# A GpSimd transfer that adds, and fewer sum operations, in the seven-product steps of the output blocks

### What does this kernel compute?

```python
mix = jnp.concatenate([y_m, y_a], axis=-1).astype(x.dtype)
x = x + mix @ w_out
return _rmsnorm(x, final_norm_gain)
```

### Which lines change?

The six quads of each of the three output block pairs get functions of their own. Called by tile (h, k), block h and row tile k, the four raw weight tiles of a quad are 00, 01 (first ring step) and 10, 11 (second). GpSimd, once both steps are loaded, issues a transfer from SBUF to SBUF that adds tile 00 into tile 10, in place. From that sum u1 the tile's own split serves as a weight sum's split. VectorE makes u2 = 11 - u1 (512 wide) and, in one operation of 1024, the other two sums, 00 + u2 and 01 + u2. ScalarE rounds all three sums in one operation of 1536, and VectorE makes their low parts in one of 1536. The first slot's low part now comes ahead of the sums. The signs of u1 and u2 differ from the sums before, and so the epilogue subtracts in two places. Before, a quad had seven VectorE and four ScalarE operations; now it has five and three, and one transfer of 256 KB. The seven products keep their number and come in another order.

```diff
+            def out_seven(w, r, shared_free):
+                ...
+                if first:
+                    for sem_, value in shared_free:
+                        pe.wait_ge(sem_, value)
+                pe.wait_ge(b_lo_done, n + 1)
+                passes(shared[P1][:, :], x_tile(0, 0), w_tile(0, 0), first, final)
+                into_own(0, 0, x_tile(0, 1), w_tile(0, 1)).then_inc(pe_used, 1)
+                pe.wait_ge(lo_done, w.start + (r + 2))
+                passes(shared[P5][:, :], x_sum(S1), w_tile(1, 0), first, final)
+                into_own(1, 0, x_sum(S4), w_tile(1, 1)).then_inc(pe_used, 1)
+                pe.wait_ge(u_lo, n + 1)
+                passes(shared[P6][:, :], x_sum(S2), w_sum(0), first, final)
+                passes(shared[P7][:, :], x_sum(S3), w_sum(1), first, final)
+                into_own(0, 1, x_tile(1, 1), w_sum(2)).then_inc(t_used, 1)
@@ scalar
+            def split_out_seven(w, r):
+                q, n = w.start + r, nth_out(w, r)
+                s = r % RING
+                sum_hi, _, sum_raw = w.t
+                act.wait_ge(pe_used, q - RING + 1)
+                act.wait_ge(w_loaded[s], loads(w, r))
+                cols = slice(2 * s * BW, (2 * s + 2) * BW)
+                act.activation(w_hi[:, cols], w_raw[:, cols], ACT.Copy).then_inc(hi_done, 1)
+                act.wait_ge(pe_used, q - RING + 2)
+                act.wait_ge(w_loaded[s + 1], loads(w, r))
+                act.wait_ge(u1_in[n % 2], n // 2 * 16 + 16)
+                cols = slice((2 * s + 2) * BW, (2 * s + 4) * BW)
+                act.activation(w_hi[:, cols], w_raw[:, cols], ACT.Copy).then_inc(hi_done, 1)
+                act.wait_ge(lo_done, q + 1)
+                act.wait_ge(t_used, w.before(r))
+                act.activation(sum_hi[:, 0:3 * BW], sum_raw[:, :], ACT.Copy).then_inc(u_hi, 1)
@@ vector
+            def lo_out_seven(w, r):
+                ...
+                dve.wait_ge(hi_done, q + 1)
+                pair_lo(0).then_inc(b_lo_done, 1)
+                dve.wait_ge(w_loaded[s + 1], loads(w, r))
+                dve.wait_ge(u1_in[n % 2], n // 2 * 16 + 16)
+                if n:
+                    dve.wait_ge(u_lo, n)
+                else:
+                    dve.wait_ge(t24_lo, w.before(r))
+                dve.tensor_tensor(sum_raw[:, 0:BW], tile(1, 1), tile(1, 0), ALU.subtract
+                                  ).then_inc(u2_done, 1)
+                dve.wait_ge(u2_done, n + 1)
+                dve.wait_ge(w_loaded[s], loads(w, r))
+                dve.tensor_tensor(sum_raw[:, BW:].rearrange("p (i c) -> p i c", i=2),
+                                  w_raw[:, 2 * s * BW:(2 * s + 2) * BW].rearrange(
+                                      "p (i c) -> p i c", i=2),
+                                  sum_raw[:, 0:BW].unsqueeze(1).broadcast_to([P, 2, BW]), ALU.add
+                                  ).then_inc(lo_done, 1)
+                dve.wait_ge(hi_done, q + 2)
+                pair_lo(1).then_inc(lo_done, 1)
+                dve.wait_ge(u_hi, n + 1)
+                dve.wait_ge(lo_done, q + 2)
+                dve.tensor_tensor(sum_lo[:, 0:3 * BW], sum_raw[:, :], sum_hi[:, 0:3 * BW].bitcast(F32),
+                                  ALU.subtract).then_inc(u_lo, 1)
@@ vector, the block pairs' epilogue
-                    dve.tensor_tensor(u, x[P6][:, :], x1_copy[:, :], ALU.add).then_inc(two_sums_done, 1)
+                    dve.tensor_tensor(u, x[P6][:, :], x1_copy[:, :], ALU.subtract
+                                      ).then_inc(two_sums_done, 1)
...
-                    for h in (1, 0):
-                        last = dve.tensor_tensor(res[:, 1, out_cols(p, h)], w, xres[:, h, 1, :], ALU.add)
+                    for h, op in ((1, ALU.add), (0, ALU.subtract)):
+                        last = dve.tensor_tensor(res[:, 1, out_cols(p, h)], xres[:, h, 1, :], w, op)
@@ gpsimd
+            def first_sum(w, r):
+                s, n = r % RING, nth_out(w, r)
+                for h in range(2):
+                    pool.wait_ge(w_loaded[s + h], loads(w, r))
+                if n > 1:
+                    pool.wait_ge(u1_in[n % 2], n // 2 * 16)
+                pool.dma_start(w_raw[:, (2 * s + 2) * BW:(2 * s + 3) * BW],
+                               w_raw[:, 2 * s * BW:(2 * s + 1) * BW], accum_op=ALU.add
+                               ).then_inc(u1_in[n % 2], 16)
```

More of the change, by code:

```diff
@@ L594, in hybrid_layer @@
         t_used = sem("t_used")
+        u1_in = [sem("u1_in0"), sem("u1_in1")]
+        u2_done = sem("u2_done")
+        b_lo_done = sem("b_lo_done")
+        u_hi = sem("u_hi")
+        u_lo = sem("u_lo")
         x1_copied = sem("x1_copied")
@@ L623, in loads, with nth_out @@
             return w.start * (LOADED // RING) + LOADED * (r // RING + 1)
+        def nth_out(w, r):
+            return w.before(r) - out_two(0).base
         def two_step(r):
@@ L1034, in two, with x_tile, x_sum, w_tile @@
                         seven(w, r, shared_free, sums_free, own_free)
+            def out_seven(w, r, shared_free):
+                s, c, n = r % RING, w.steps[r][0], nth_out(w, r)
+                own, shared = w.own, w.shared
+                first, final = w.within(r) == 0, w.within(r) + 1 == w.quads
+                (sum_hi, sum_lo), (weights_hi, weights_lo, _) = w.s, w.t
+                def x_tile(t, k):
+                    return [m[:, 2 * c + k, t * P:(t + 1) * P] for m in (lhs_hi, lhs_lo)]
+                def x_sum(f):
+                    return [m[:, f, SEVEN.index(c), :] for m in (sum_hi, sum_lo)]
+                def w_tile(h, k):
+                    cols = slice((2 * (s + h) + k) * BW, (2 * (s + h) + k + 1) * BW)
+                    return w_hi[:, cols], w_lo[:, cols]
+                def w_sum(i):
+                    return [m[:, i * BW:(i + 1) * BW] for m in (weights_hi, weights_lo)]
+                def into_own(h, t, a, b):
+                    return passes(own[h][t][:, :], a, b, w.opens(r, h, t), w.closes(r, h, t))
+                if first:
[11 more added lines that the diff above has]
+                into_own(0, 1, x_tile(1, 1), w_sum(2)).then_inc(t_used, 1)
+            def out_two_products(w, shared_free):
+                for r, (c, h) in enumerate(w.steps):
+                    if not w.few(r):
+                        eight(w, r)
+                    elif h == 0:
+                        out_seven(w, r, shared_free)
             pe.wait_ge(pre_dve, 10)
@@ L1214, in _ @@
                     pe.wait_ge(acc1_free, B_OUT)
-                    two(out_two(p), ((out0_free, 1), (out1_free, 1)))
+                    out_two_products(out_two(p), ((out0_free, 1), (out1_free, 1)))
                 else:
                     pe.wait_ge(seven_free, out_two(p).index)
-                    two(out_two(p), ((eight_free, p),))
+                    out_two_products(out_two(p), ((eight_free, p),))
             pe.wait_ge(seven_free, out_two(TWOS).index)
@@ L1742, in _ @@
                 elif w.steps[i][1] == 0:
-                    split_seven(w, i)
+                    split_out_seven(w, i)
             act.wait_ge(sq_done, N_OUT - 1)
@@ L2076, in lo_seven, with tile, pair_lo @@
                                   ALU.subtract).then_inc(t24_lo, 1)
+            def lo_out_seven(w, r):
+                q, n = w.start + r, nth_out(w, r)
+                s = r % RING
+                sum_hi, sum_lo, sum_raw = w.t
+                def tile(h, k):
+                    return w_raw[:, (2 * (s + h) + k) * BW:(2 * (s + h) + k + 1) * BW]
+                def pair_lo(h):
+                    cols = slice(2 * (s + h) * BW, (2 * (s + h) + 2) * BW)
+                    return dve.tensor_tensor(w_lo[:, cols], w_raw[:, cols], w_hi[:, cols].bitcast(F32),
+                                             ALU.subtract)
+                dve.wait_ge(hi_done, q + 1)
[21 more added lines that the diff above has]
+                                  ALU.subtract).then_inc(u_lo, 1)
             def shared_products(w, into, part):
@@ L2466, in _ @@
                 elif w.steps[i][1] == 0:
-                    lo_seven(w, i)
+                    lo_out_seven(w, i)
             def final_sum(t):
@@ L2545, in _ @@
             head(HEADS_M - 1)
+            def first_sum(w, r):
[7 more added lines that the diff above has]
+                               ).then_inc(u1_in[n % 2], 16)
+            for r in range(TWOS * TWO_STEPS):
+                w, i = two_step(r)
+                if w.few(i) and w.steps[i][1] == 0:
+                    first_sum(w, i)
             for t in range(TT):
```

### What did one profiled run look like?

One profiled execution on the slowest core, in us unless ns is written; L12 is line 12 of the kernel. 1 busy time (PEld: TensorE's weight loads), 2 busy tenths in 40 slices (PEclk: granted clock), 3 DMA queues, 4 the chain that ended last, 5 costly groups with the idle time before them and its releaser, 6 DMA issues.

```text
span 1743.6 us, 23455 instructions
## 1 busy us (share of the span) xinstructions
PE 1731.7 (99%) x8000; PEld 1438.6 (83%) x8000; DVE 1314.3 (75%) x1679; ACT 947.6 (54%) x1318; POOL 20.1 (1%) x33
## 2 busy tenths in 40 slices
PE   9999999999999999999999999999999999999997
PEld 7888888888888888888888888888888888888886
DVE  7557786576675656667888888788888988888876
ACT  7545554555565555544555555555555565464553
POOL 0000000000000000000000000000000000000000
PEclk9999999999999999999999999999999999999999
DMA  9657656545455454555656665666466656666674
GB/s 384 241 175 240 207 201 219 182 162 187 157 169 174 164 181 160 176 174 202 221 185 209 206 216 180 215 207 214 171 219 214 208 192 209 217 223 208 218 264 182
DMA packets 98325, 354.59 MB, mean 203 GB/s; under 512 B 10688, under 2 KB 11200, under 8 KB 97472
## 3 DMA queue, kind: packets, MB, share of 16 engines
q1 hardware_dynamic: 94480, 336.96, 56.8%
q10 hardware_dynamic: 3760, 16.52, 2.6%
HBM read 347.67 MB, written 5.77 MB: 203 GB/s over the span
## 4 chain that ended last, share of the span: by engine, by line
PE 99%; DMA 0%; DVE 0%; ACT 0%; DVEq 0%; POOLq 0%; issue 0%; SPq 0%; POOL 0%; ACTq 0%
PE acc_a L728 13%; PE acc_a L730 13%; PE acc_a L729 13%; PE acc_b L728 12%; PE acc_b L730 12%; PE acc_b L729 12%; PE bank_xy L730 3%; PE bank_xy L728 3%; PE bank_xy L729 3%; PE bank_z L730 2%; PE bank_z L728 2%; PE bank_z L729 2%; PE bank_v L730 1%; PE bank_v L729 1%; PE bank_v L728 1%; PE bank_z L1072 1%
## 5 line engine op out<-in xcount | busy, mean ns | idle before, releaser
L1782 DVE TENSOR_TENSOR w_split<-w_raw,w_split 128x1024 fp32r<-128x1024 f32 x495 | 600.0, 1223 | 262.6 <-ACT w_split L1260 252.3
L1260 ACT ACTIVATE w_split<-w_raw 128x1024 fp32r<-128x1024 f32 x494 | 518.5, 1056 | 369.3 <-PE acc_b L730 176.8
L728 PE MATMUL acc_a<-w_split,lhs_hi 128*128 128x512 f32 x968 | 379.4, 392 | 0.0
L730 PE MATMUL acc_a<-w_split,lhs_lo 128*128 128x512 f32 x968 | 377.2, 390 | 0.0
L729 PE MATMUL acc_a<-w_split,lhs_hi 128*128 128x512 f32 x968 | 377.2, 390 | 0.0
L728 PE MATMUL acc_b<-w_split,lhs_hi 128*128 128x512 f32 x890 | 348.4, 391 | 0.0
L730 PE MATMUL acc_b<-w_split,lhs_lo 128*128 128x512 f32 x890 | 346.7, 390 | 0.0
L729 PE MATMUL acc_b<-w_split,lhs_hi 128*128 128x512 f32 x890 | 346.5, 389 | 0.0
L730 PEld LDWEIGHTS acc_a<-w_split,lhs_lo 128*128 128x128 f32 x968 | 181.7, 188 | 38.5
L728 PEld LDWEIGHTS acc_a<-w_split,lhs_hi 128*128 128x128 f32 x968 | 181.8, 188 | 35.4 <-DVE w_split L1782 1.1
L729 PEld LDWEIGHTS acc_a<-w_split,lhs_hi 128*128 128x128 f32 x968 | 181.8, 188 | 33.9
(11 more groups left out here) (457 smaller groups left out, 2159.6 us busy)
## 6 DMA issues: line engine op xcount, KB each, us to landing
w_raw<-in_w_all SPq DMA_DIRECT2D x614, 512.0 KB
m_s_lo<-s_lo_kept ACTq DMA_DIRECT2D x4, 1536.0 KB, 7.2
wide<-in_x SPq DMA_DIRECT2D x8, 512.0 KB, 10.5
xres<-in_x ACTq DMA_DIRECT2D x8, 512.0 KB, 5.4
out_y<-wide SPq DMA_DIRECT2D x8, 512.0 KB, 3.6
gained_x<-in_x_cols_first SPq DMA_DIRECT2D x6, 512.0 KB, 7.7
toe<-in_toe_bias ACTq DMA_DIRECT2D x4, 512.0 KB, 5.1
gain_f<-in_final_norm_gain ACTq DMA_DIRECT2D x1, 2048.0 KB, 10.5
```

Source lines behind the costliest of these rows:

```text
L728: pe.matmul(dst, a[0], b[0], start=start, stop=False)
L730: return pe.matmul(dst, a[1], b[0], start=False, stop=stop)
L1260: act.activation(w_hi[:, cols], w_raw[:, cols], ACT.Copy).then_inc(hi_done, 1)
L1782: dve.tensor_tensor(w_lo[:, cols], w_raw[:, cols], w_hi[:, cols].bitcast(F32), ALU.subtract).then_inc(lo_done, 1)
```

### What were the times without the change?

| what | before |
|---|---|
| time, median of 3 runs | 1745.38 us |
| span of the profiled execution | 1743.6 us |
| TensorE busy | 1731.7 us, 99% |
| VectorE busy | 1314.3 us, 75% |
| ScalarE busy | 947.6 us, 54% |
| GpSimd busy | 20.1 us, 1% |
| weight loads, share of the 16 DMA engines | 56.8% |
| mean granted TensorE clock | 0.998 |

### What was predicted before the run?

TensorE was taken to bound the output blocks; a 7.4 us loop plus a 3.5 us transfer, against its 10.2 us period and a 3.6 us lead, summed to 0 change: 1746.0 us forecast, between 1744.6 and 1763.0.

### What happened to the run time?

Run time went up by 3.8%.

The changed kernel takes 1813.15 us (median of 4, 1809.04 to 1814.12) for 1745.41 us before: a ratio of 1.0385, 95% interval 1.0371 to 1.0399, or 67.7 us more. The forecast was 1746.0 us in a range up to 1763.0. It is slower by far, and by the mechanism that the forecast named as its other side (there with 1760 us): a slot of the weight ring that comes free too late.

A forecast was written before the change was run, and what follows sets the result against it.

The forecast's parts named there:

- its other side: Output block pairs: transfer takes 4.5 us, each quad loses 1.7 us, 4.9 us per pair after the lead; 1760 us; slower 0.41.
- Nothing can be gained: Output blocks: TensorE is busy throughout and its product count unchanged, so less VectorE and ScalarE work only changes their lead.
- The loop and TensorE's period: Second ring slot: load, transfer, difference, sum, low part, next load take 7.4 us plus the transfer, against TensorE's 10.2 us.
- The transfer: GpSimd's adding transfer in each quad: 3 to 4 us expected; up to 2.8 us costs nothing, at 3.5 us the sum is 0.
- The second slot's load: Weight ring's second slot: its next load taken as 4.0 us, where the first slot's took 3.4 us.
- its worst case: Adding transfer with signal, descriptors and queueing: 4.5 us, each quad loses 1.7 us, giving 1760 us.
- a lead of 3.6 us: First quad of a block pair: sums ready 3.6 us before use; five more quads can use it up at 0.7 us each.

### Why was the prediction wrong?

The main cause of the slowdown: VectorE and ScalarE wait for the adding transfer, 6.3 us from issue to landing, inside the loop that gives a slot of the four-slot weight ring back to the next load. The turn then takes 14.58 us on the mean where TensorE needs 10.2 us of work, and 15 such turns are 65.7 us too long, for 67.7 us measured. With the sum made by VectorE in 0.68 us, and all else as changed, the kernel took 1745.07 us for 1744.97 before, and TensorE never waited. With an eighth of the bytes the transfer took 4.5 us (median), the turn 12.88 (mean), and the kernel lost 37.1 us; with a plain copy it was 4.8, 13.46 and 46.9. The turn less the transfer is 8.3, 8.4 and 8.7 us in the three kernels, and 15 turns over 10.2 us give 65.7, 40.2 and 48.9 us for the 67.7, 37.1 and 46.9 that were measured: the loop is shown by its own arithmetic, to some 3 us. With the same transfer and two eight-product chunks between two quads in place of one, the kernel took 1764.49 us, and nine turns of 17.35 us for 15.66 of TensorE's work make up 15.2 of the 15.4 us that it lost beside 4.1 us of added matmuls.

Point by point:

- "Nothing can be gained": right. TensorE had been busy in the whole of the output blocks, the products kept their number, and the shorter work of VectorE (1300.4 us busy for 1314.3) gave nothing back; with the sum made by VectorE and no transfer the ratio was 1.0000, interval 0.9991 to 1.0010.
- The loop and TensorE's period as what decides: right. The forecast had a loop of load, transfer, difference, sum, low part and next load around the second slot, and 10.2 us of period, and so the chain that the trace shows.
- The step that failed is the size of two terms. The transfer was put at 3 to 4 us, scaled from a load of 512 KB that lands in 5.4 us; it measured 6.3. The second slot's load was put at 4.0 us, near the 3.4 us of the first slot's; it measured 5.05 in one turn of the trace, and by the mean turn some 5.2. With 3.1 us of VectorE the loop was to be 7.4 + 3.5 = 10.9 us, and was 14.6.
- Why the transfer was mis-sized: 3.5 us is about what it takes where few weight packets move beside it. With the quads further apart it landed in 3.5 us in one quad and in 3.7 us on the median, its first packet after 1.4 to 1.5 us in the nine quads that do not open a block pair. In the changed kernel it is issued just as two freed slots have 1 MB of weights under way, and its first packet moves after 1.5 to 3.7 us. The forecast named queueing, but gave it too little (4.5 us in its worst case), and did not ask what is in flight at that moment, though its own loop says when that is. That the queueing is the cause of the difference rests on these times; no run took the weight loads away alone, and a few transfers at the start of a block pair were slow (6.6 us) with an early first packet. A part of the 6.3 is no queueing: the plain copy took 4.8, so the addition costs 1.5. Why the load took 5 us stays open; with the shorter transfers, too, some 5.3 to 5.6 us are left for it.
- The sensitivity was not drawn. At 10.9 us the loop stood 0.7 us over the period, held off by a lead of 3.6 us. Every further us costs 15 us of kernel time once the lead is used up. With 6 us for the transfer and 5 for the load the forecast's own sum (4.2 us over the period, five turns, less the lead, three pairs) gives about 1798 us, and 1808 without the lead; its range ended at 1763.
- The lead itself was too large. The first quad of a pair should have had 3.6 us in hand, since ScalarE was to start on its second slot 5.4 us ahead of TensorE. But ScalarE has to wait for the transfer as well. In the first pair this was issued at 1442.80 and VectorE went on at 1450.57, 7.8 us later, 1 us ahead of the quad's first product (1451.58), and TensorE already waited 0.61 and 0.52 us in that quad.

The Trainium skill, "DMA: Bandwidth & Descriptors", section "Anatomy of one DMA — SWDGE (gpsimd) path", gives a DMA of GpSimd as 2.0 us and bytes over 436e3. By that page 256 KB are an estimate of 2.6 us. The plain copy's fastest transfer, 2.7 us, agrees with it; the medians do not: 4.8 us for the plain copy and 6.3 with the addition, both with the weight loads beside them, and with the addition no transfer took less than 3.2 us.

TensorE's 23.1 us of additional busy time are not a second loss beside the loop. A part of them is the granted clock. In the kernel after, the stretches below (us, then the engines' busy us; the last three columns are clock, DMA share, GB/s) lie behind a wait of 4.3 us that ended at 1469.47. In the first two the clock is 0.50, which is the lower of TensorE's two levels, 1.2 of 2.4 GHz, and in the third it goes back.

```profile
1470.00:1472.00 2.00, 2.00 (x6) 1.54 (x5) 2.00 (x2) 1.88 (x3) 0.00 (x0) 0.50 0.83 287
1472.00:1474.00 2.00, 2.00 (x6) 1.51 (x6) 2.00 (x3) 0.87 (x1) 0.00 (x0) 0.50 0.63 205
1474.00:1476.00 2.00, 2.00 (x8) 1.61 (x7) 1.00 (x1) 0.00 (x0) 0.86 (x1) 0.75 0.96 264
```

The clock fell so in eight places of the output blocks, and not after every wait: the matmuls after waits of 3.0 us (1619.59) and 2.2 us (1527.03) start at 1.00. The other part comes with each wait, at the full clock too: with the quads further apart no matmul of the output blocks up to 1740 us ran at the low level, and 16 waits went with 5.5 us of added busy time, 0.34 each. By that the 28 waits of the changed kernel make an estimate of 9.6 of the 23.1 us, and the low clock the rest.

But the loop runs over VectorE, the transfer and the load, and TensorE only catches up with it: at the full clock it would wait longer, and the turn would stay 14.6 us. Seen from TensorE the 68.6 us of span are 45.6 of waits and 23.1 of added busy time; seen from the loop they are 65.7 and the first quads. That it is the same time is argued from the order of the waits and was not tried at a fixed clock.

### What carries over to other kernels?

A transfer that works in place on a buffer of a ring belongs into the ring's loop with its full latency, however idle its engine is: add up load, transfer, every reader up to the release, and compare with the consumer's period before looking at busy shares. Here an engine's operation of 0.7 us could not be traded for a transfer of 6.3 us, since the loop had 1 or 2 us of room; beside the path transfers of the same size cost nothing. Whoever moves such a step has to trace again which slot it gets and what frees that slot: with a second chunk between two quads the loop grew by 4.4 us of other work. A forecast of a transfer's time has to say what else is queued on the DMA engines at its issue, and where a loop stands near the period, the range has to allow for the price of one more us times the number of turns.

### What did the runs show of the hardware?

- A 256 KB transfer of GpSimd within SBUF, with addition, landed after 3.7 us on the median (3.2 at the least) with less weight traffic beside it, and after 6.3 us (4.0 to 7.7) with two 512 KB loads under way; its first packet moved 1.4 us after the issue at the earliest and up to 3.9 us after it. With 32 KB in as many packets it still took 4.5 us in the same place.
- The addition costs DMA time: with the same 4.72 MB the queue had 1.5% of the engines' span with adding and 0.7% with plain copies, and the latency was 6.3 and 4.8 us. The Trainium skill, "Collectives: The Full Stack", section "The bandwidth ceiling: the fold count and why AG ≠ RS ≠ AR", says of ReduceScatter that it is slower because the add needs two source reads, not because the add costs cycles, and that this doubles the read traffic. The two shares, about 2 to 1, are in line with it for a transfer within a core; the runs do not tell reads from cycles.
- Eighteen such transfers beside the path, 4.72 MB in all, slowed nothing that can be measured: ratio 1.0001, interval 0.9992 to 1.0011.
